# Moving modulation pairs, weight splits, one zeroing and the filler matmuls in a two-layer hybrid trunk step

### Which function is being tuned?

```python
mod = silu(c) @ w_ada[l] + b_ada[l]          # 6 x 1024 shifts, scales, gates; for both groups
h = layer_norm(x) * (1.0 + sc1) + s1
hy, wq, wk, wv, rq, rk, rv, rg, cq, ckv, krope, gate_cols = split_columns(h @ p['w_in'])
y_a = hyena_mixer(hy, p)                      # long convolution, written as DFT products
y_b = window_attention(...)                   # 4 heads, window and sink
y_c = retention_mixer(rq, rk, rv, rg, ...)    # 4 heads, chunks of 128
y_d = dense_attention(mla_queries(...), ...)  # latent attention, 4 heads
merged = sum(sigmoid(gate_cols[i]) * (y_i @ w_br_i))
x = layer_norm(ALPHA * x + g1 * (merged @ w_out))
x = layer_norm(ALPHA * x + g2 * moe(h2, p))   # 16 experts, grouped top 2
```

### Which lines change?

It moves stages of the list, changes where some splits are due, moves DVE's rqd and mask work and its second spectral product, moves the zeroing on POOL, gives `mod_rows` another place in memory, and takes away fills. Five blocks (pairs 8 to 12) go to rv1, rg0, rg1, wq and wk; the others keep their distance from each other and stand earlier by five pairs, so that few are left in the second attention. The first time that a block's row is copied, ACT now waits for the last filter job (`fil3`) and not for the spectral products.

```diff
 def stages():
+    blocks = iter(range(ADA_FIRST, ADA_BLOCKS))
+    def block():
...
-         ("rv1", ["rv2", "rv3"], [f"rv1{t}" for t in range(NT)]),
-         ("rg0", ["rg0", "rg1"], [f"rg0{t}" for t in range(NT)]),
+         ("rv1", ["rv2", "rv3"], [f"rv1{t}" for t in range(NT)]), *block(),
+         ("rg0", ["rg0", "rg1"], [f"rg0{t}" for t in range(NT)]), *block(),
          ("yv", [], ["yv0", "yv1"]),
-         ("rg1", ["rg2", "rg3"], [f"rg1{t}" for t in range(NT)]),
+         ("rg1", ["rg2", "rg3"], [f"rg1{t}" for t in range(NT)]), *block(),
          ("uT", [], [f"uT{t}" for t in range(NT)]),
-         ("wq", ["wq0", "wq1"], ["wq0", "wq1"]),
-         ("wk", ["wk"], ["wk"]),
+         ("wq", ["wq0", "wq1"], ["wq0", "wq1"]), *block(),
+         ("wk", ["wk"], ["wk"]), *block(),
          ("U1", [], [f"U1{f}" for f in range(FT)])]
...
-        for d, b in ([(1, 0)], [(1, 1), (1, 2)], [(1, 3)])[t]:
-            s += [gate(d, b), *block()]
+        for b in ([0], [1, 2], [3])[t]:
+            s += [gate(1, b)] + (block() if b != 2 else [])
...
-          ("vD", [], ["vD0", "vD1"]),
-          ("rD", [], ["rD0", "rD1"]), gate(2, 0), *block(), *block()]
+          ("vD", [], ["vD0", "vD1"]), *block(),
+          ("rD", [], ["rD0", "rD1"]), gate(2, 0), *block()]
...
-            s += [gate(d, b)] + (block() if (d, b) != (3, 2) else [])
+            s += [gate(d, b)] + ([*block()] if (d, b) == (2, 2) else []) + ([mod(ADA_BLOCKS - 1)] if (d, b) == (2, 3) else [])
...
-    s += [mod(ADA_BLOCKS - 1), gate(3, 3),
-          ("ycT", [], [f"ycT{k}" for k in range(4)])]
+    s += [("ycT", [], [f"ycT{k}" for k in range(4)]), gate(3, 3)]
...
 SPLIT_AT = split_stages()
+for (at, _, _), (then, _, _), (later, _, _) in zip(stages(), stages()[1:], stages()[2:]):
+    if at.startswith("gate") and then[0] == "p":
+        SPLIT_AT[later] = SPLIT_AT.pop(at) + SPLIT_AT[later]
-FILL_STAGE = {"hy": 2, "rg0": 6, "ro0": 3, "pB0": 9, "gate13": 3, "gate21": 3, "oD0": 3, "oD1": 3, "br0": 3, "rt": 4, "cn": 3, "m0": 4}
-FILL_UNIT, FILL_TILE, FILL_EXPERT = 1, 22, 16
+FILL_STAGE = {"rg0": 2, "pB0": 4, "rt": 4, "cn": 3}
+FILL_TILE, FILL_EXPERT = 22, 16
...
-                    + [region(R1, 9472 + ADA_UNITS * P * (n % 2), ADA_UNITS * P) for n in range(ADA_FIRST, ADA_BLOCKS)])
+                    + [region(GR, 5376 + ADA_UNITS * P * (n % 2), ADA_UNITS * P) for n in range(ADA_FIRST, ADA_BLOCKS)])
...
                 for n, u in enumerate(us):
-                    if int(job[1:]) < ADA_FIRST:
-                        fill(job, FILL_UNIT, slice(256, 512), free=False)
...
+                    elif name == "ra1" and l == 0:
+                        pool.wait_ge(cst_rest_ready, 48)
+                        settle(pool)
+                        for at in range(0, N_SLOT, P):
+                            n = min(P, N_SLOT - at)
+                            pool.dma_start(slot_rows[at:at + n, :], cst[0:n, 0:D]).then_inc(rows_cleared, 16)
...
-                        act.wait_ge(Yc_ready, nth(l, Yc_ready, 2))
-                        act.wait_ge(Ys_ready, nth(l, Ys_ready, 2))
+                        job = f"fil3{FT - 1}1"
+                        act.wait_ge(filled[bank(job)], filling(l, job))
...
+                elif name == "rv1":
+                    product_c(0)
+                elif name == "rg0":
+                    dve.wait_ge(rq_ready, nth(l, rq_ready, 2))
...
-                elif name == "U1":
-                    product_c(1)
...
                     dve.drain().then_inc(AT_ready, 1)
+                    if h == 1:
+                        product_c(1)
```

More of the change, by code:

```diff
@@ L114, in stages @@
 def stages():
+    blocks = iter(range(ADA_FIRST, ADA_BLOCKS))
+    def block():
+        n = next(blocks)
+        return [ada(n)] + ([mod(n - 1)] if n > ADA_FIRST else [])
     s = [ada(n) for n in range(ADA_FIRST)] + [mod(n) for n in range(ADA_FIRST)] + [
@@ L138, in stages @@
         s += [(f"ro{h}", [], [f"ro{h}"])]
[L139 to L144, removed]
     s += [("yu", [], ["yu0", "yu1"]),
@@ L168, in stages @@
         for d, b in ([(2, 1), (2, 2)], [(2, 3), (3, 0)], [(3, 1), (3, 2)])[t]:
-            s += [gate(d, b)] + (block() if (d, b) != (3, 2) else [])
+            s += [gate(d, b)] + ([*block()] if (d, b) == (2, 2) else []) + ([mod(ADA_BLOCKS - 1)] if (d, b) == (2, 3) else [])
         s += [(f"pD{t}", [], [f"pD{t}{h}" for h in range(HEADS)]), (f"oD{t}", [], [f"oD{t}"])]
-    s += [mod(ADA_BLOCKS - 1), gate(3, 3),
-          ("ycT", [], [f"ycT{k}" for k in range(4)])]
+    assert not list(blocks)
+    s += [("ycT", [], [f"ycT{k}" for k in range(4)]), gate(3, 3)]
     for d in range(DT):
@@ L1600, in one_layer @@
                                        st_out[:, 1, :].rearrange("k (h v) -> k h v", h=HEADS)).then_inc(outs_stored, 16)
-                        if l == 0:
-                            for at in range(0, N_SLOT, P):
-                                n = min(P, N_SLOT - at)
-                                pool.dma_start(slot_rows[at:at + n, :], cst[0:n, 0:D]).then_inc(rows_cleared, 16)
                     elif name == "dT":
@@ L2409, in _ @@
                         dve.drain().then_inc(vtok_ready, 1)
-                elif name in ("rv1", "wq"):
-                    if name == "rv1":
-                        product_c(0)
-                        dve.wait_ge(rq_ready, nth(l, rq_ready, 2))
-                        dve.wait_ge(E_ready, nth(l, E_ready, 1))
-                        for x in range(2):
-                            V.tensor_tensor(rqd[:, x, :, :], rqd[:, x, :, :], rq[:, :, LP:TOK], ALU.mult)
-                        dve.drain().then_inc(rqd_ready, 1)
-                        dve.wait_ge(E_ready, nth(l, E_ready, 1))
-                        for x in (1, 2):
-                            V.tensor_tensor(E[:, :, x, :], E[:, :, x, :],
-                                            dst[:, 3 + x:4 + x, :].to_broadcast([P, HEADS, P]), ALU.mult)
-                        dve.drain()
-                        V.tensor_tensor(E[:, :, 1, :], E[:, :, 1, :], E[:, :, 2, :], ALU.add)
-                        dve.drain()
-                        V.tensor_copy(E[:, :, 2, :], E[:, :, 1, :])
-                        dve.drain()
+                elif name == "rv1":
+                    product_c(0)
+                elif name == "rg0":
+                    dve.wait_ge(rq_ready, nth(l, rq_ready, 2))
+                    dve.wait_ge(E_ready, nth(l, E_ready, 1))
+                    for x in range(2):
+                        V.tensor_tensor(rqd[:, x, :, :], rqd[:, x, :, :], rq[:, :, LP:TOK], ALU.mult)
+                    dve.drain().then_inc(rqd_ready, 1)
+                    for x in (1, 2):
+                        V.tensor_tensor(E[:, :, x, :], E[:, :, x, :],
+                                        dst[:, 3 + x:4 + x, :].to_broadcast([P, HEADS, P]), ALU.mult)
+                    dve.drain()
+                    V.tensor_tensor(E[:, :, 1, :], E[:, :, 1, :], E[:, :, 2, :], ALU.add)
+                    dve.drain()
+                    V.tensor_copy(E[:, :, 2, :], E[:, :, 1, :])
+                    dve.drain()
                 elif name == "yv":
```

### What does the profiler show before the change?

The page is one execution under the profiler, slowest core; times in us unless marked ns, Lnnn a source line. Parts: engine busy times, 40 slices in busy tenths (PEclk is TensorE's granted clock), DMA queues, the critical chain, the costliest instruction groups (busy, mean ns, idle before and its releaser), DMA issues.

```text
span 1682.2 us, 28237 instructions
## 1 busy us (share of the span) xinstructions
PE 1502.6 (89%) x9288; PEld 1228.7 (73%) x9288; DVE 896.5 (53%) x1541; ACT 709.5 (42%) x1153; POOL 118.6 (7%) x159
## 2 busy tenths in 40 slices
PE   7899997899999789998679999989999986999991
PEld 4779886687887577776459798877868875777661
DVE  1754544342434757666646547343443367577657
ACT  3353415442224534565343533344412345365644
POOL 0001102000000020110100101000000000111010
PEclk9899998999999999999889999989999998999996
DMA  9422247342335077998563221534333431799961
GB/s 345 154 76 88 64 154 298 130 173 85 122 124 175 1 257 281 336 338 323 196 256 109 68 88 51 185 115 171 130 99 119 146 106 45 282 342 338 339 250 66
DMA packets 81640, 295.34 MB, mean 176 GB/s; under 512 B 10808, under 2 KB 11112, under 8 KB 79952
## 3 DMA queue, kind: packets, MB, share of 16 engines
q1 hardware_dynamic: 66384, 236.79, 40.3%
q0 software_dynamic: 15104, 56.65, 9.1%
HBM read 266.48 MB, written 29.61 MB: 176 GB/s over the span
## 4 chain that ended last, share of the span: by engine, by line
PE 51%; DVE 19%; DMA 13%; ACT 6%; issue 5%; DVEq 4%; ACTq 1%; POOL 1%; SPq 0%; POOLq 0%
PE psum L968 6%; PE psum L969 6%; PE psum L970 6%; PE psum L1359 5%; DMA ring<-units_in 5%; DVE ring_lo L2220 3%; DMA rows_by_slot<-RE 3%; DVE ring_lo L2322 2%; PE psum L1481 2%; DMA ring<-units_ada 2%; PE psum L1483 2%; PE psum L1482 2%; PE psum L987 2%; PE psum L989 1%; PE psum L988 1%
## 5 line engine op out<-in xcount | busy, mean ns | idle before, releaser
L2322 DVE TENSOR_TENSOR ring_lo<-ring,u_hi 128x1024 fp32r<-128x1024 f32 x116 | 143.8, 1240 | 319.7 <-ACTq L1854 316.3
L968 PE MATMUL psum<-x_hi,u_hi 128*128 128x384 f32 x736 | 258.5, 351 | 11.5 <-DVEq L2324 5.6
L969 PE MATMUL psum<-x_lo,u_hi 128*128 128x384 f32 x736 | 249.3, 339 | 0.0
L970 PE MATMUL psum<-x_hi,ring_lo 128*128 128x384 f32 x736 | 249.2, 339 | 0.0
L1853 ACT ACTIVATE u_hi<-ring 128x1024 fp32r<-128x1024 f32 x116 | 122.8, 1058 | 272.1 <-DMA ring<-units_in 187.2
L968 PEld LDWEIGHTS psum<-x_hi,u_hi 128*128 128x128 f32 x736 | 140.6, 191 | 26.4 <-DVEq L2324 9.4
L2220 DVE TENSOR_TENSOR ring_lo<-ring,w_hi 128x1024 fp32r<-128x1024 f32 x104 | 127.4, 1225 | 54.6 <-ACTq L1758 47.1
L969 PEld LDWEIGHTS psum<-x_lo,u_hi 128*128 128x128 f32 x736 | 140.9, 191 | 1.5
L970 PEld LDWEIGHTS psum<-x_hi,ring_lo 128*128 128x128 f32 x736 | 140.6, 191 | 0.0
L1757 ACT ACTIVATE w_hi<-ring 128x1024 fp32r<-128x1024 f32 x104 | 110.3, 1061 | 43.7 <-DMA ring<-units_moe 25.6
L1130 PE MATMUL psum<-condS,cst 128*128 128x256 f32 (+1 forms) x400 | 104.3, 404 | 27.4 <-DMA X<-x_in 8.6
(11 more groups left out here) (407 smaller groups left out, 2924.8 us busy)
## 6 DMA issues: line engine op xcount, KB each, us to landing
ring<-units_moe SPq DMA_DIRECT2D x132, 512.0 KB, 6.7
ring<-units_in SPq DMA_DIRECT2D x116, 512.0 KB, 3.6
ring<-units_ada SPq DMA_DIRECT2D x96, 512.0 KB, 4.5
R<-units_moe SPq DMA_DIRECT2D x60, 512.0 KB, 7.2
ring<-units_br SPq DMA_DIRECT2D x32, 320.0 KB, 2.9
ring<-units_out SPq DMA_DIRECT2D x16, 512.0 KB, 3.4
rows_by_slot<-cst POOLq DMA_DIRECT2D x14, 512.0 KB, 11.8
GR<-rows_by_slot POOLq DMA_DIRECT2D x14, 512.0 KB, 5.3
```

What stands on the lines that cost most here:

```text
L968: mm(o, hi[:, c], x_hi[:, k, :], start=k == 0, stop=False)
L969: mm(o, hi[:, c], x_lo[:, k, :], start=False, stop=False)
L970: i = mm(o, lo[:, c], x_hi[:, k, :], start=False, stop=k == DT - 1)
L2322: V.tensor_tensor(ring_lo[:, slot_of(u), :], ring[:, slot_of(u), :, :].rearrange("p a b -> p (a b)"), u_hi[:, n % 2, :].bitcast(F32), ALU. ...
```

### What were the times without the change?

| what | us |
|---|---|
| median of 3 runs | 1686.12 (1685.95 to 1694.72) |
| the profiled execution | 1684.05 |
| its span | 1682.2 |
| PE busy in the span | 1502.6 (89%) |
| DVE, ACT, POOL busy | 896.5, 709.5, 118.6 |

### What did the forecast say?

PE was taken as the bound. Both layers' common terms (24.9 us), openings (5.6) and d (7.4) make 37.9 us, less 3.6 for the clock: 34.3 us net, 1684.05 to 1649.75; with the median's 2.07, 1652 us, range 1634 to 1678.

### Faster or slower?

Faster: a run takes 1.6% less time than it did.

The changed kernel took 1662.24 us (median of 4, 1659.37 to 1671.58) beside 1690.32 us for the kernel before on the same chip: ratio 0.9842, 95% interval 0.9808 to 0.9876. Taken a second time (the last experiment) it was 1653.35 us beside 1690.72, ratio 0.9792 (0.9764 to 0.9821). The forecast, 1652 of 1686.12 us, is 0.9798. The two intervals just meet: by the medians 28 and 37 us were won where 34 were forecast.

The account below looks back on a forecast made before the run.

Parts of the forecast that it names:

- a: Openings of both layers: taking fills away wins 1.2 us in layer 0 and 4.4 us in layer 1.
- b: At rg0 and rg1: fewer fill passes and no wait for DVE's split of rg1, 2.9 us per layer.
- Rival A: Ring loads late among the projections: b, c, f win 0, openings and d their low bounds; 1671 us, chance 0.24.
- c: Retention: DVE's second product moved behind ra1 lets ro0 start without fill or wait, 1.2 us per layer.
- d: pB1 and oB1: second pair, split and zeroing no longer in the way, 5.4 us in layer 0, 2.0 in layer 1.
- e: At gate13: the six fill passes behind PE's wait for ACT go, 1.2 us per layer.
- f: From qD to gate21: double pair, load wait and fill go, new 2.1 us wait at sD0; 1.5 us per layer.
- g: At oD0 and oD1: DVE's copies are done earlier, 1.5 and 1.8 us per layer.
- h: At br0: gate33 now covers the fill and the wait for ACT's copies of ycT, 2.35 us per layer.
- Clock: Attention stretches: 3.6 us more per layer at 1.2 GHz, half of it lost, 3.6 us in all set against the gains.
- Rival C: Without fills, each of 32 modulation pairs brings PE down to 1.2 GHz: slower, 1725 us, chance 0.06.

Follow-up runs that it names:

- the last experiment: The changed kernel run again unchanged, for a second trace and more runs: 1653.35 us beside 1690.72, ratio 0.9792.

### Why was the prediction right, and where it wasn't?

The total came out at the forecast in the second measurement and 10 us short in the first, inside the range in both. That it came so near is in part luck. In the second trace the rows that were forecast at nothing gave 5.5 us, and the others gave 25 of 37.9 us, of which the forecast had set aside only 3.6 for the clock. Point by point:

- **a.** Layer 0 fell out of the term's bounds: -3.8 and -0.6 us for 1.2, with 0 as the low bound. The step that failed is the reading of a DMA share of 0.97 as a limit that fills can only shorten. It left out who shares these engines: POOL's constants, which decide when hy1 lands. The size wanders from trace to trace: in the six with this opening rv1 ends between 133.8 and 138.6 us, and at 134.9, 133.8 and 133.4 in the three with the fills. Layer 1 was 4.4 us forecast and 2.2 and 3.3 measured; m0 did start right behind ACT's copy, but m0 to m7 ran at 1.2 GHz.
- **b.** 2.9 us per layer forecast, 1.6 and 1.8 measured in layer 0, -0.3 and 0.5 in layer 1. Two things were mis-sized: a split of rg1 behind three products of DVE, one of which runs beside POOL's in layer 1 (1.65 us), and a wait of 0.47 and 0.77 us at wk, for which 0.3 was charged for all four units (0.36 in layer 0 and nothing over 0.3 in layer 1 of the second trace). The fills at rg0 also held PE up for less than their rows say, 2.40 and 0.78 us, so that 1.6 us went and not 1.85. Rival A's cause, late loads, was not what failed: input units landed in 3.6 us after as before.
- **c.** 1.2 forecast, 1.1 to 1.2 measured; ro0 doesn't wait and ro2 waits 0.95 to 0.98 us, as told.
- **d, e.** 9.8 forecast over both layers, 7.0 and 7.2 measured. pB1 follows the probabilities by 0.1 and 0.6 us in the first trace, but without the 3 us of idle time that were told: PE is at 1.2 GHz for 10.2 us from pB0 on and comes there only then (where it is not, PE idles 3.6 us, as in layer 1 with the rotations first). oB1's wait is 2.24 and 1.78 us, in the second trace 1.02 and 2.24, not 0.64: the norm on DVE stands ahead of the copies once the second block doesn't hide it. The zeroing did delay the loads in the kernel before, as told, but only those of the second block; with the block gone its move had nothing left to give. Of the sign that both layers' attention stretches would be within 1 us of each other the second trace has it (0.3) and the first has not (4.5).
- **f.** The new wait at sD0 was named, with its cause: 2.1 us forecast, 3.3 and 3.4 measured (3.3 and 3.1 in the second trace), since g21 is issued right behind a modulation unit, lands 4.28 us after issue instead of 3.6 and is split at 1152.52, 7.0 us after the read, not 5.9. It is the mis-sized term whose repair was worth most.
- **g, h.** The waits at oD1 (0.63 for 0.64) and br0 (none) are as forecast. From sD0 to br0 7.5 us were won in layer 1, and 5.8 and 6.3 in layer 0, where 7.85 were forecast for f, g and h.
- **Clock.** 3.6 us as a lump was too little. The attention stretches of both layers have 34.2 us at 1.2 GHz before and 47.8 and 51.2 after, 13.7 and 17.1 more where 7.2 were allowed; with half of it lost, as the forecast reckons, that is 7 to 8.5 us (an estimate). In one stretch of each trace the clock is under the 0.93 that the forecast named as its sign. Rival C never came near. And the forecast took fills and waits one by one. That the same fills lose 20 us when taken from one kernel and win some 20 us when taken from the other was in none of its cases. The kernel with only the fills gone shows how far such a count can be off: by this reasoning it should have won 7.4 us, and it lost 20.
- **cq to pB0**, at nothing in the forecast, gave 0.5 to 1.6 us: the waits for splits at ck and ahead of it, up to 1.50 us, are gone in both traces. That the new distance between blocks did it is not shown; single waits of 0.94 and 1.56 us stand there in two of the variants.

### What carries over to other kernels?

A filler matmul is to be judged with the wait behind it: it costs nothing while that wait lasts and can keep PE's clock through it (at ro0 it did, at pB0 four of them didn't), and it costs its time once the wait is gone; so take the wait away first, by reordering the engine that is late, and the fill after it. When blocks move, list for each engine what stands ahead of the first instruction that PE waits for (here rotations behind a split, copies behind a norm, a split behind a product): such a place is cured by an order, not by a new place for the block. Here that gave 3.5 us per layer once, 1.6 us in one layer once, and nothing once, because the next wait took it. A stretch with the DMA engines full is not a fixed length: who gets them first decides when the one transfer that matters lands.

### What did the runs show of the hardware?

- A wait of 2.36 us at ro0, instead of the same time filled with matmuls, was followed by 10 us at 1.2 GHz; together 4.8 us. In the same trace a wait of 2.66 us at oD1 was followed by none.
- Counted from the DMA packets of the changed kernel's first trace, from 38 to 44 us POOL's transfers moved 2.2 MB and SP's queue, issued earlier and with one or two input units still to land, 0.4 MB. The two moved the same number of packets, 110 and 109; POOL's were of 20 KB in the mean, SP's of 3.6. In the kernel before it is 107 and 116 packets, 2.1 and 0.4 MB.
- A DVE product with both operands in SBUF took 2.59 to 2.62 us beside POOL's product and 0.95 us alone, in layer 1 of all eight traces of the changed kernel and its variants that have it ahead of rg1's split. In the three of the kernel before and its variants the same product took 0.95 us: it met POOL's only once the change had shifted them against each other. POOL's own product took 2.36 us in the changed kernel's first trace, and 1.85 us with DVE's out of the way. The Trainium skill, "SBUF — State Buffer", section "Who interferes with whom", says that such a pair contends. The trace agrees; the forecast looked for it at the splits of the retention, where c came out as without it.
